# The merge rule of the mixer's chains: positions by count or by a table of spacings

### Which function is being tuned?

```python
x = x + 0.5 * post1(SwiGLU_1(pre1(x)))
h = pre2(x); z = h @ w_in                  # 1024 -> 4872 columns
# A: sliding-window (128) attention, 8 heads, 2 kv heads, learned sinks
# B: causal conv (width 4) on q/k/v + SiLU, then the gated delta rule:
a = strict_lower(k_beta @ k.T * decay) + I           # chunks of 64 rows
sol = triangular_solve(a, [k_beta * exp(gc), v * beta])
def step(s, ...):                                    # serial over the sequence
    v_new = v_u - k_cum @ s
    o = q_dec @ s + qk @ v_new
    s = s * g_tot + k_dec.T @ v_new
m = (sigmoid(gA) * (oA @ w_a) + sigmoid(gB) * (oB @ w_b)) @ w_out
x = x + post2(m)
x = x + 0.5 * post3(SwiGLU_2(pre3(x)))
```

### What was edited?

Each step gets a space, and its position is the sum of the spaces ahead of it in its chain, plus half the first space, over the chain's total. Dense units count 1.7 each, and the two kinds that only other engines work on, silu and soft, 0.2. The steps and their order within a chain stay; only the interleaving of the chains differs.

```diff
+SPACE = {'dec': 4.5, 'ck': 2.5, 'kkt': 2.6, 'ntr': 1.9, 'l1': 1.7, 'l2': 1.7, 'l3': 1.7, 'l4': 1.7, 'l5': 1.7, 'yl': 1.2,
+         'a0': 4.5, 'b0': 2.3, 'c0': 1.6, 'a1': 4.5, 'b1': 2.3, 'c1': 1.6, 'od': 0.8,
+         'sx': 1.6, 's1': 1.7, 's2': 1.7, 'sv': 2.2, 'sk': 2.0, 'so': 2.5, 'sn': 1.0}
+
+
 def weave(*lists):
 
-    out = [((i + 0.5) / len(x), n, v) for n, x in enumerate(lists) for i, v in enumerate(x)]
+    out = []
+    for n, x in enumerate(lists):
+        space = [SPACE[v[1]] if v[0] == 'D' else 0.2 if v[0] in ('silu', 'soft') else 1.7 for v in x]
+        at = 0.0
+        for v, w in zip(x, space):
+            out.append(((at + 0.5 * space[0]) / sum(space), n, v))
+            at += w
     return [v for _, _, v in sorted(out, key=lambda y: y[:2])]
```

### What did one profiled run look like?

How to read it: one execution, slowest core, us unless ns; L and a number is a source line. 1 busy time by engine, 2 the same in 40 slices (tenths; PEclk the granted TensorE clock), 3 DMA queues, 4 the chain that set the end, 5 groups by cost and what they waited for, 6 DMA issues and landing times.

```text
span 2353.6 us, 37658 instructions; the slowest of 8 cores (2315.9 to 2353.6 us)
## 1 busy us (share of the span) xinstructions
PE 1917.4 (81%) x13915; PEld 1021.8 (43%) x13915; DVE 795.1 (34%) x1408; ACT 766.4 (33%) x1564; POOL 420.5 (18%) x477
## 2 busy tenths in 40 slices
PE   4979969999568778776777775298996999979998
PEld 2434454444225445443455654144443444454443
DVE  2232222332334544544454533222234232131311
ACT  1222232221354444453554441024354121131211
POOL 1010100010121222222312234222232010100101
PEclk9989989999778889888999885598998999999999
DMA  8941132152300000004000017364067820120201
GB/s 158 193 118 36 37 101 63 46 126 45 92 18 4 6 28 6 6 9 48 10 6 18 6 38 164 99 147 155 28 171 178 179 81 19 63 82 1 90 1 54
DMA packets 66009, 160.50 MB, mean 68 GB/s; under 512 B 15395, under 2 KB 33315, under 8 KB 60806
## 3 DMA queue, kind: packets, MB, share of 16 engines
q1 hardware_dynamic: 48886, 107.12, 14.1%
q0 software_dynamic: 16944, 50.97, 13.2%
HBM read 168.37 MB, written 42.65 MB: 90 GB/s over the span
## 4 chain that ended last, share of the span: by engine, by line
PE 67%; DVE 9%; ACT 7%; DMA 6%; issue 6%; POOL 3%; another core or an unknown queue 1%; SPq 0%; DVEq 0%; ACTq 0%; POOLq 0%
PE ps L507 14%; PE ps L510 14%; PE ps L527 12%; PE ps L595 5%; PE ps L938 5%; DVE acc L1377 2%; PE ps L945 2%; PE ps L971 2%; ACT P L1188 1%; DVE nmax L1508 1%; PE ps L747 1%; DMA hB<-h_d 1%; PE ps L709 1%; PE ps L752 1%; DMA obC<-ob_d 1%
## 5 line engine op out<-in xcount | busy, mean ns | idle before, releaser
L507 PE MATMUL ps<-hT,wup 128*128 128x512 bf16 (+1 forms) x1760 | 373.0, 357 | 35.2 <-DVE hT L1284 20.2
L510 PE MATMUL ps<-hT,wup 128*128 128x512 bf16 (+1 forms) x1760 | 366.3, 352 | 0.0
L527 PE MATMUL ps<-wdn,actT 128*128 128x512 bf16 x1496 | 331.3, 382 | 23.6 <-DMA wdn<-w_down 13.6
L1334 DVE TENSOR_TENSOR actT<-ps,sg 128x512 bf16<-128x512 f32 (+1 forms) x220 | 134.3, 612 | 538.5 <-PE ps L510 497.5
L1654 POOL TENSOR_TENSOR Xr<-Xr,tmp 128x1024 f32<-128x1024 f32 x51 | 119.6, 2344 | 1079.2 <-DVE tmp L1321 1035.1
L1038 ACT ACTIVATE sg<-ps 128x512 bf16<-128x512 f32 (+1 forms) x220 | 117.0, 533 | 504.6 <-PE ps L507 484.1
L507 PEld LDWEIGHTS ps<-hT,wup 128*128 128x128 bf16 x1760 | 162.5, 100 | 207.9 <-issue 49.2
L510 PEld LDWEIGHTS ps<-hT,wup 128*128 128x128 bf16 x1760 | 162.4, 100 | 172.1 <-issue 10.6
L595 PE MATMUL ps<-hB,wfm 128*128 128x512 bf16 (+1 forms) x840 | 198.5, 389 | 45.3 <-DMA hB<-h_d 37.6
L527 PEld LDWEIGHTS ps<-wdn,actT 128*128 128x128 bf16 x1496 | 145.4, 98 | 201.0 <-issue 33.5
L1377 DVE SCALAR_TENSOR_TENSOR acc<-st,convw,acc 128x512 f32<-128x512 f32 x144 | 119.1, 831 | 92.7 <-ACT acc L1085 43.6
(11 more groups left out here) (254 smaller groups left out, 2405.5 us busy)
## 6 DMA issues: line engine op xcount, KB each, us to landing
wup<-w_up POOLq DMA_DIRECT2D x22, 1024.0 KB, 17.6
x_d<-Xr SPq DMA_DIRECT2D x34, 512.0 KB, 4.2
Xr<-x_d SPq DMA_DIRECT2D x34, 512.0 KB, 4.2
Xn<-x_d SPq DMA_DIRECT2D x17, 512.0 KB, 4.9
Xn<-x_p SPq DMA_DIRECT2D x16, 512.0 KB, 6.7
Xr<-x_p SPq DMA_DIRECT2D x16, 512.0 KB, 4.4
y_p<-Xr SPq DMA_DIRECT2D x16, 512.0 KB, 2.7
wdn<-w_down POOLq DMA_DIRECT2D x4, 1536.0 KB, 48.5
```

Of the source, the lines that this page charges most:

```text
L507: x = e.matmul(bank(k, b, T), lhsT=k.wup[:, j, 0, c, :], rhs=k.hT[:, c, 0:T], start=(c == 0), stop=(c == 7))
L510: x = e.matmul(bank(k, b + 1, T), lhsT=k.wup[:, j, 1, c, :], rhs=k.hT[:, c, 0:T], start=(c == 0), stop=(c == 7))
L527: x = e.matmul(bank(k, b + hh), lhsT=k.actT[:, j, i * 128:(i + 1) * 128], rhs=k.wdn[:, j, hh * 512:(hh + 1) * 512], start=(j == 0), stop=( ...
L1334: e.tensor_tensor(out=k.actT[:, j, 0:T], in0=bank(k, (i % 3) * 2 + 1, T), in1=k.sg[i % 2][:, 0:T], op=ALU.mult).then_inc(*S['actT'].by(w, ...
```

### How long did it take before?

| | us |
|---|---|
| time, median of 3 (2347.95 to 2352.86) | 2349.28 |
| the profiled execution, its own time | 2355.36 |
| its span, slowest core (the others from 2315.9) | 2353.6 |
| TensorE matmuls busy | 1917.4 (81%) |
| VectorE busy | 795.1 (34%) |
| ScalarE busy | 766.4 (33%) |
| GpSimd busy | 420.5 (18%) |
| TensorE's part of the chain that ended last | 67% |

### Faster or slower?

New time over old: 1.0198, so slower.

The changed kernel takes 1.0198 of the time before, with a 95% interval of 1.0162 to 1.0234. It took 2394.2 and 2399.0 us, a mean of 2396.6, against 2347.95 to 2352.86 us before. On the chip some executions of every kernel here, two of the changed one's four, run some per cent longer at a lower granted clock; all times and ratios in this document leave them out.

What follows compares the result with a forecast made beforehand. The prediction took TensorE, busiest but not full, to be held up by waits for other engines' short results in the mixer. It summed 2349 - 44 (three waits) + 20 (inverse's levels) = 2325 us, range 2290 to 2365.

Steps and rivals of the forecast that it cites:

- What bounds the mixer: TensorE's waits for short results: Mixer's steady part: TensorE is busy 76 of 100 us, the rest being waits for other engines' short results that arrive late.
- Three waits would give half of their 88 us back, 44 us: Mixer: wider distances shorten TensorE's waits for P, Oz and Ug, 35.9 + 12.0 + 40.0 us; about 44 us won.
- The inverse's levels would pay 20 us: Triangular inverse: levels pressed into a tile's second half; their waits, with the yl, c1, od bunch, grow by about 20 us.
- Why the levels would wait: VectorE's copy behind a convolution: Inverse's levels: VectorE's copy of Pw queues behind a convolution's three operations; waits for Pw were 24.6 us; no separate size.
- The delta rule's steps only gain: Delta rule in the mixer: the distance between so and sn grows, shortening a wait; no cost for these steps was counted.
- The strongest way to the other side: the levels bind, 2375 us: Inverse: four gaps in 16 tiles add 1.5 us each, 96 us against 44 to 88 won; slower by over 0.2%: 0.27.

### Why was the prediction wrong?

The measured outcome: merging the mixer's chains by the table of spacings made the kernel 2.0% slower (1.0162 to 1.0234), about 2397 us where 2325 were forecast in a range up to 2365. The main cause is ScalarE's order. By the table, each tile's second attention step (a1) comes ahead of the inverse's level 2 (l2) in the list that all engines follow. So short copies on ScalarE queue behind a1's exponentials, which wait for VectorE's maximum and with the table load take 2.9 us: the 0.4 us copy of Ptw that level 3 needs, and the copy `st` of a convolution, behind which VectorE's copy of Pw stands. With the exponentials put behind the copy of Ptw on ScalarE alone, 26 of the 47 us came back (1.0087 of the time before); with a1 moved behind l2 on all engines, 34.

- *What bounds the mixer: TensorE's waits for short results.* Right. The mixer's steady part grew from 709.9 to 744.0 us. As means of the cores, TensorE's waits there and around it grew by 31 us and its matmuls' busy time by 13 us (1916.7 to 1929.7, the six cores whose matmul records are complete); together that is 44 us, nearly the whole loss.
- *Three waits would give half of their 88 us back, 44 us.* The right waits, and sized too low: those for P (the attention's exponentials), Oz (the delta rule's output) and Ug (GpSimd's input to the decay) fell from 88 to 27 us, by 61.
- *The inverse's levels would pay 20 us.* This step failed: the term for the levels was mis-sized. The waits for the levels' inputs, Pw, Ptw, kdec and Y, rose by 61 us (24.6 + 1.5 + 4.6 before; 43.1 + 25.8 + 16.3 + 6.7 after), three times the term and as much as the three waits gave. The term leaned on the levels' waits in the old order, which was about to go. The new list could be read without a run: `a1 sk silu conv l2 l3`, with two levels side by side in 12 of 16 tiles, where the forecast had a dense unit between any two, and the exponentials of a1 ahead of both. Only a part of these 61 us is ScalarE's order: with that put right, 18 of them went.
- *Why the levels would wait: VectorE's copy behind a convolution.* Half of it. VectorE's copy did stand behind a convolution, but in a stall of 6.99 us that was followed back, the convolution itself waited 4.10 us for a chain that leads to ScalarE's exponentials. The forecast didn't look at what ScalarE's queue would hold. (The wait of 1.53 us that it read from the old trace stood behind the second attention output, c1, and not c0.)
- *The delta rule's steps only gain.* Missed, a term of 34 us put at nothing: two of these steps, s2 and sv, now wait 36.5 us for Xs, 2.2 before. In one of these waits, of 3.28 us, VectorE did six operations of two convolutions, 6.59 us, right ahead of the subtraction that sv needs. With the delta rule's chain alone put back by count these waits stayed (37.1 us) and the time was 1.024 of that before, so what they cost in the end is open.
- *The strongest way to the other side: the levels bind, 2375 us.* The right direction and the right place, and 22 us short. It was given 27%, together with all other ways to be slower. Its mechanism, a little more wait in every gap between levels, isn't what the trace shows: 13 waits of up to 9.2 us make the 43 us for Pw.

In sum, by the waits of the slowest core: 61 us less for P, Oz and Ug, 61 more for the levels, 34 more for the delta rule's steps, where the forecast had 44 less and 20 more.

The remaining 0.6 to 0.9% after that one step is put right wasn't isolated. With a1 moved on all engines the waits for Pw (32 us against 25 before), kdec (20 against 5) and Xs (36 against 2) remain, so the close places of the levels and the new places of the delta rule's steps both stay possible causes of it.

### What carries over to other kernels?

Where one list orders several engines that each work in order, a spacing that suits a chain by itself says little: write out the merged order of one period, and on each engine look at what stands right ahead of every short copy that the next step of a long chain needs. Put such a copy ahead of work that waits for a third engine, on that engine alone if the common list can't change. Taking away some waits makes the remaining chain bind; size the new ones from the new order, not from the old trace.

### What did the runs show of the hardware?

After a stall TensorE ran slower for a while. From 1215 to 1222 us, in the 6.99 us wait, it was nearly idle (0.51 us busy); in the 2.8 us after it the granted clock was 0.50, the 1.2 GHz level, and a level's 16 matmuls took 1.12 us instead of 0.68. They took 1.12 us after the 3.67 us wait too, with only ScalarE's order changed, and 0.68 us after the 1.53 us wait of the kernel before. The changed kernel, the stretch before, the stretch after, and the next (busy us of PE, PEld, DVE, ACT and POOL, then the granted clock):

```profile
1215.00:1222.00 7.00, 0.51 (x18) 0.37 (x14) 2.69 (x5) 4.63 (x9) 0.37 (x2) 0.82 0.01 2
1222.00:1226.00 4.00, 3.50 (x56) 3.42 (x57) 1.53 (x5) 0.37 (x1) 0.00 (x0) 0.50 0.00 0
1226.00:1232.00 6.00, 5.91 (x75) 3.54 (x73) 2.91 (x4) 4.28 (x7) 0.18 (x1) 0.97 0.01 3
```

So such a wait costs more than its own length. For the same 13915 matmuls core 0 was busy 1917.4 us before and 1932.4 us after, 15 us on top of the longer waits; that the clock makes all of it wasn't tested.

A table load on ScalarE takes 1.28 us in every row shown here, and the exponentials start within 0.01 us of its end (1214.94 + 1.28, then 1216.23).
